# Token and weight loads in pieces, two heads of a chunk per attention step, dummy products ahead of norms and routings

## What was changed

The tokens signal per tile and the first weight unit is loaded, rounded and split in four pieces of 512 KB; loads of constants, indexer keys and router weights are issued later. A step of the prompt attention now takes the two heads of one chunk, which lie in the two halves of the partitions, into two PSUM banks; TensorE adds the mask as a product of an identity with it in fp32r, the factor 1/8 is applied when q is copied, VectorE takes negated maxima straight from PSUM, and ScalarE's exponential reads PSUM. The sample attention's mask product is in fp32r too, and its maximum is negated in the reduction. Ahead of the waits for normed tiles (`warm`) and for the routing stand products whose results are not used. Core of the diff:

```diff
     index_step(NSEQ + 1)
-    for n in range(16):
-        qt, cc, par = n // 8, n // 2 % 4, n % 2
-        take(("attn", qt, cc, par), n % 4)
+    for n in range(18):
+        for par in range(2):
+            if n < 16:
+                take(("attn", n, par), 2 * (n % 2) + par)
         if n >= 2:
             take(("pturn", n - 2), 4 + n % 2)
             take(("pv", n - 2), 6 + n % 2)
-    for n in (16, 17):
-        take(("pturn", n - 2), 4 + n % 2)
-        take(("pv", n - 2), 6 + n % 2)
...
+        def first_lines():
+            return [slice(2 * i, 2 * i + 2) for i in range(KC // 2)]
+
         def high_part(act, d):
             key = PARTED[d]
-            wait_landed(act, key)
+            if d:
+                wait_landed(act, key)
             wait_let_go(act, HIGH_BEFORE[key])
-            for k in ([slice(0, 4), slice(4, 8)] if d == 0 else [slice(0, 8)]):
+            for i, k in enumerate(first_lines() if d == 0 else [slice(0, KC)]):
+                if d == 0:
+                    act.wait_ge(first_in[i], 16)
                 act.activation(rounded(key)[:, k], weights(key)[:, k], ACT.Copy).then_inc(high_ready, 1)
...
+                sp.dma_start(X[0:ROWS[t], t, :], token_rows(A["x_p"], A["x_s"], t)).then_inc(x_in[t], 16)
...
+                if (kind, u) == PARTED[0]:
+                    for i, k in enumerate(first_lines()):
+                        sp.dma_start(weights((kind, u))[:, k], unit_source(kind, u)[:, k]).then_inc(first_in[i], 16)
+                    continue
...
+            wait_landed(pool, PARTED[2])
...
+            ps = fill(("counts", L))
+            for i in range(5):
+                pe.matmul(ps[:, :], C["ident"], com[:, 0:512], start=True, stop=True)
             pe.wait_ge(chosen_ready, L + 1)
-            ps = fill(("counts", L))
...
+            def warm(ps, n):
+
+                for i in range(n):
+                    pe.matmul(ps[:, :], ident, com[:, 0:512], start=True, stop=True)
+
             def turn(name, count, then=None):
 
 
                 for t in range(3):
-                    if count is not None:
+                    if count is None:
+                        pe.wait_ge(x_in[t], 16)
+                    else:
+                        warm(fill((name, t, 0)), (6 if name == "x2" else 2, 2, 1)[t])
                         pe.wait_ge(x_ready, count + t + 1)
...
+                    if k % 2 == 0 and lines:
+                        lines(k // 2)
...
             def scores(n):
-                qt, cc, par = n // 8, n // 2 % 4, n % 2
-                nk, o = 128 * (qt + 1), 64 * (n % 2)
-                ps = fill(("attn", qt, cc, par))
-                for j in range(2):
-                    last = pe.matmul(ps[:, j * nk:(j + 1) * nk], qT[o:o + 64, 2 * cc + j, qt * 128:(qt + 1) * 128],
-                                     kT[o:o + 64, 2 * cc + j, 0:nk], start=True, stop=True)
-                last.then_inc(full(("attn", qt, cc, par)), 1)
+                qt, c = n // 8, n % 8
+                nk = 128 * (qt + 1)
+                banks = [fill(("attn", n, par)) for par in range(2)]
+                for par in range(2):
+                    own = slice(64 * par, 64 * par + 64)
+                    pe.matmul(banks[par][:, 0:nk], qT[own, c, qt * 128:(qt + 1) * 128], kT[own, c, 0:nk], start=True, stop=False)
+                if n == 0:
+                    pe.wait_ge(identr_ready, 1)
+                for par in range(2):
+                    pe.matmul(banks[par][:, 0:nk], single(identr), single(bias_p[:, qt, 0:nk]), start=False, stop=True)\
+                        .then_inc(full(("attn", n, par)), 1)
...
             scores(0)
             scores(1)
-            scores(2)
             for n in range(16):
-                qt, cc, par = n // 8, n // 2 % 4, n % 2
+                qt, c = n // 8, n % 8
                 pe.wait_ge(p_ready, n + 1)
                 ps = fill(("pturn", n))
                 for i in range(2 * (qt + 1)):
                     last = pe.transpose(ps[:, i * 128:(i + 1) * 128], P[:, n % 3, i * 128:(i + 1) * 128], ident)
                 last.then_inc(full(("pturn", n)), 1)
-                if n + 3 < 16:
-                    scores(n + 3)
+                if n + 2 < 16:
+                    scores(n + 2)
                 ps = fill(("pv", n))
                 wait_emptied(pe, "pturn", n)
-                for j in range(2):
-                    head = 2 * (2 * cc + j) + par
-                    for g in range(qt + 1):
-                        i = j * (qt + 1) + g
-                        last = pe.matmul(ps[64 * par:64 * par + 64, j * 128:(j + 1) * 128], V[:, g, head * 64:(head + 1) * 64],
+                for g in range(qt + 1):
+                    for par in range(2):
+                        i, head = par * (qt + 1) + g, 2 * c + par
+                        last = pe.matmul(ps[64 * par:64 * par + 64, 0:128], V[:, g, head * 64:(head + 1) * 64],
                                          PT[:, n % 2, i * 128:(i + 1) * 128], start=(g == 0), stop=(g == qt))
                 last.then_inc(full(("pv", n)), 1)
...
-                    pe.matmul(ps[:, 0:KEYS], rept[0:64, s % 2, :], bias_s[0:64, :], start=False, stop=True).then_inc(full(("sattn", s)), 1)
+                    pe.matmul(ps[:, 0:KEYS], single(rept[0:64, s % 2, :]), single(bias_s[0:64, :]), start=False, stop=True).then_inc(full(("sattn", s)), 1)
...
             turned("x0")
             high_part(act, 0)
+            act.dma_start(arena[:, 2 * D:2 * D + sum(ATTN_C.values())], A["c_attn"]).then_inc(attn_c_in, 16)
...
+                            act.activation(dst[:, :, t * 128:t * 128 + r], view, ACT.Copy, scale=HD ** -0.5 if i in (2, 3) else 1.0)\
+                               .then_inc(freed(("inturn", i, t)), 1)
...
+                    act.wait_ge(max_ready, 2 * n + 2)
+                    if n >= 3:
+                        wait_full(act, "pturn", n - 3)
                     c = 16 + 8 * (n % 3)
-                    for j in range(2):
-                        last = act.activation(P[:, n % 3, j * nk:(j + 1) * nk], P[:, n % 3, j * nk:(j + 1) * nk], ACT.Exp,
-                                              bias=small[:, c + 2 + j:c + 3 + j], scale=HD ** -0.5, accum_out=small[:, c + 4 + j:c + 5 + j])
-                    last.then_inc(exp_ready, 1)
+                    for par in range(2):
+                        ps = wait_full(act, "attn", n, par)
+                        act.activation(P[:, n % 3, par * nk:(par + 1) * nk], ps[:, 0:nk], ACT.Exp, bias=small[:, c + par:c + 1 + par],
+                                       accum_out=small[:, c + 4 + par:c + 5 + par]).then_inc(freed(("attn", n, par)), 1)
                 if m >= 0:
-                    qt, cc, par = m // 8, m // 2 % 4, m % 2
-                    o = 64 * (m % 2)
+                    qt = m // 8
                     ps = wait_full(act, "pv", m)
-                    copy(oT[o:o + 64, 2 * cc:2 * cc + 2, qt * 128:(qt + 1) * 128],
-                         ps[o:o + 64, 0:256].rearrange("p (c t) -> p c t", c=2)).then_inc(freed(("pv", m)), 1)
+                    copy(oT[:, m % 8, qt * 128:(qt + 1) * 128], ps[:, 0:128]).then_inc(freed(("pv", m)), 1)
...
+            for i, k in enumerate(first_lines()):
                 dve.wait_ge(high_ready, i + 1)
                 w = weights(PARTED[0])[:, k]
                 dve.tensor_tensor(single(w), w, rounded(PARTED[0])[:, k], ALU.subtract).then_inc(first_low_ready, 1)
...
+            dve.tensor_copy(single(identr), ident).then_inc(identr_ready, 1)
 
             def scale(n):
                 nk = 128 * (n // 8 + 1)
                 c = 16 + 8 * (n % 3)
-                dve.wait_ge(exp_ready, n + 1)
+                for par in range(2):
+                    wait_emptied(dve, "attn", n, par)
                 step(dve.reciprocal(small[:, c + 6:c + 8], small[:, c + 4:c + 6]))
                 view = P[:, n % 3, 0:2 * nk].rearrange("p (j k) -> p j k", j=2)
                 dve.tensor_tensor(view, view, small[:, c + 6:c + 8].unsqueeze(2).to_broadcast([128, 2, nk]), ALU.mult).then_inc(p_ready, 1)
 
             for n in range(16):
-                qt, cc, par = n // 8, n // 2 % 4, n % 2
-                nk = 128 * (qt + 1)
+                nk = 128 * (n // 8 + 1)
                 c = 16 + 8 * (n % 3)
-                ps = wait_full(dve, "attn", qt, cc, par)
-                if n >= 3:
-                    wait_full(dve, "pturn", n - 3)
-                view = P[:, n % 3, 0:2 * nk].rearrange("p (j k) -> p j k", j=2)
-                dve.tensor_tensor(view, ps[:, 0:2 * nk].rearrange("p (j k) -> p j k", j=2),
-                                  bias_p[:, qt, 0:nk].unsqueeze(1).to_broadcast([128, 2, nk]), ALU.add).then_inc(freed(("attn", qt, cc, par)), 1)
-                wait_emptied(dve, "attn", qt, cc, par)
-                step(dve.tensor_reduce(small[:, c:c + 2], view, AX, ALU.max))
```

(6 more changed lines are left out.)

## The program it belongs to

```python
def sparse_attend(q, k_sel, v_sel, valid):          # 16 heads of 64
    s = jnp.einsum('qhd,qshd->qhs', q, k_sel) * ATTN_HEAD_DIM ** -0.5
    p = jax.nn.softmax(jnp.where(valid[:, None, :], s, -jnp.inf), axis=-1)
    return jnp.einsum('qhs,qshd->qhd', p, v_sel)
...
for i in range(DEPTH):                              # the same for xs, the sample tokens
    mp = attention(xp, w_in_attn) @ w_out_attn if i == 0 else retention(xp, w_in_ret) @ w_out_ret
    xp = layer_norm(DEEPNORM_ALPHA * xp + mp, ln_gain[i, 0], ln_bias[i, 0])
    xp = layer_norm(DEEPNORM_ALPHA * xp + moe(xp, w_router, w_exp_gate[i], w_exp_up[i], w_exp_down[i]), ln_gain[i, 1], ln_bias[i, 1])
```

## Baseline

| what | value |
|---|---|
| median of 3 runs | 1239.7 us (1238.57 to 1240.75) |
| the profiled execution | 1238.49 us, span 1236.8 us |
| TensorE (PE) busy | 1104.4 us, 89% |
| VectorE (DVE) busy | 584.9 us, 47% |
| ScalarE (ACT) busy | 329.1 us, 27% |
| share of the chain that ended last: PE / DVE / DMA | 76% / 10% / 9% |
| PE waits for the norm's last step (L2228) | 19.9 us, 7 times, longest 8.4 us |
| PE waits for the first tokens | 12.8 us, once |
| PE waits for the routing ahead of the counts (L892) | 6.9 us in each layer |
| PE waits for expert weights (L944) | 10.8 us, 4 times |

### Profiler output for the unedited kernel

One profiled execution on the slowest core, in us unless ns is written; L12 is line 12 of the kernel. 1 busy time (PEld: TensorE's weight loads), 2 busy tenths in 40 slices (PEclk: granted clock), 3 DMA queues, 4 the chain that ended last, 5 costly groups with the idle time before them and its releaser, 6 DMA issues.

```text
span 1236.8 us, 14283 instructions
## 1 busy us (share of the span) xinstructions
PE 1104.4 (89%) x5410; PEld 662.1 (54%) x5410; DVE 584.9 (47%) x1113; ACT 329.1 (27%) x520; POOL 42.5 (3%) x77
## 2 busy tenths in 40 slices
PE   3999989779779999898799999999898799998992
PEld 2877656444544343433588865555776634343430
DVE  2667487461622332223876435576753512223325
ACT  3234435330411111112244322314531311111111
POOL 3000000000000000000000001011000000000000
PEclk8899986998789999999699999999999699999996
DMA  9223462385529999988133466898537589999961
GB/s 304 82 98 140 146 251 99 110 306 197 238 100 429 427 427 430 427 353 326 37 136 136 136 221 226 302 351 295 203 132 287 227 346 428 427 430 427 412 246 43
DMA packets 62793, 319.71 MB, mean 258 GB/s; under 512 B 4930, under 2 KB 4962, under 8 KB 50322
## 3 DMA queue, kind: packets, MB, share of 16 engines
q1 hardware_dynamic: 54290, 288.93, 59.3%
q0 software_dynamic: 8160, 28.80, 6.3%
q10 hardware_dynamic: 288, 1.23, 0.3%
HBM read 296.05 MB, written 22.89 MB: 258 GB/s over the span
## 4 chain that ended last, share of the span: by engine, by line
PE 76%; DVE 10%; DMA 9%; issue 2%; ACT 2%; SPq 0%; DVEq 0%; POOL 0%; ACTq 0%; POOLq 0%
PE bank L1105 29%; PE bank L944 16%; PE bank L973 7%; DMA ring<-in_w_exp_up 7%; PE bank L911 4%; PE bank L1362 2%; PE bank L1202 1%; PE bank L923 1%; PE bank L1081 1%; DMA ring<-in_w_in_attn 1%; PE bank L1229 1%; PE bank L1352 1%; PE bank L924 1%; PE bank L1377 1%; DVE Xt L2224 1%
## 5 line engine op out<-in xcount | busy, mean ns | idle before, releaser
L1105 PE MATMUL bank<-ring_parts,XTt_parts 128*128 128x512 f32 (+1 forms) x624 | 201.3, 402 | 7.7 <-DVE ring_parts L2060 7.1
L1105 PE MATMUL bank<-ring_parts 128*128 128x512 f32 x616 | 197.3, 397 | 0.0
L944 PE MATMUL bank<-ring,XTt 128*64 128x512 f32 x768 | 169.5, 598 | 12.8 <-DMA ring<-in_w_exp_up 10.8
L1105 PEld LDWEIGHTS bank<-ring_parts,XTt_parts 128*128 128x128 f32 x624 | 118.6, 194 | 39.5 <-issue 14.9
L1105 PEld LDWEIGHTS bank<-ring_parts 128*128 128x128 f32 x616 | 118.3, 193 | 26.1 <-issue 1.5
L944 PEld LDWEIGHTS bank<-ring,XTt 128*64 128x64 f32 x768 | 56.9, 138 | 122.4 <-issue 106.4
L1890 DVE TENSOR_TENSOR arena<-XTt,bank 128x512 f32<-128x512 f32 x16 | 17.1, 1072 | 210.2 <-PE bank L944 210.2
L973 PE MATMUL bank<-ring,arena 128*64 128x512 f32 x512 | 116.5, 608 | 0.0
L666 DVE TENSOR_TENSOR ring_parts<-ring,ring_parts 128x4096 fp32r<-128x4096 f32 x22 | 97.2, 4420 | 29.6 <-ACT ring_parts L661 29.4
L661 ACT ACTIVATE ring_parts<-ring 128x4096 fp32r<-128x4096 f32 (+1 forms) x24 | 83.3, 3476 | 13.9 <-DMA ring<-in_w_in_ret 6.9
L1515 ACT ACTIVATE arena<-bank 128x512 f32<-128x512 f32 (+6 forms) x123 | 56.4, 485 | 97.4 <-PE bank L1105 57.8
(11 more groups left out here) (256 smaller groups left out, 1279.5 us busy)
## 6 DMA issues: line engine op xcount, KB each, us to landing
ring<-in_w_exp_down SPq DMA_DIRECT2D x32, 2048.0 KB, 13.2
ring<-in_w_exp_up SPq DMA_DIRECT2D x32, 2048.0 KB, 16.0
ring<-in_w_exp_gate SPq DMA_DIRECT2D x16, 2048.0 KB, 12.5
arena<-in_w_exp_gate SPq DMA_DIRECT2D x16, 2048.0 KB, 17.7
ring<-in_w_in_ret SPq DMA_DIRECT2D x12, 2048.0 KB, 9.6
ring<-in_state_ret SPq DMA_DIRECT2D x16, 1024.0 KB, 6.8
out_state_s<-ring POOLq DMA_DIRECT2D x16, 1024.0 KB, 6.6
ring<-in_w_in_attn SPq DMA_DIRECT2D x7, 2048.0 KB, 8.4
```

The source lines that it names most:

```text
L944: last = pe.matmul(ps[64 * j:64 * j + 64, :], xs[:, k, x0:x0 + 64], w[:, k, :], start=(k == 0), stop=(k == KC - 1))
L1105: last = pe.matmul(ps[:, 0:width], x(t, a, k), w[c][:, k, 0:width], **at)
```

## Expected

TensorE was taken to carry the chain for most of the span, with the change acting on what holds it up. Gains of 10 + 8 + 6 + 5 = 29 us gave 1211 us, most likely between 1199 and 1225 us.

## Timing with the edit

The edit saved 1.1% of the run time.

The kernel after takes 1224.07 us (median of 4 runs, 1223.01 to 1225.27) against 1239.13 us before: a ratio of 0.9886, with a 95% interval from 0.9866 to 0.9905. About 15 us are won, half of the 29 us forecast; 1224 us lies just inside the range.

A forecast was written before the change was run, and what follows sets the result against it.

The forecast's parts named there:

- Start: Kernel start: first weight piece split by about 13 us, projection behind it TensorE's own work, about 10 us arriving at the end.
- Prompt attention: Prompt attention, second half: addition moves to TensorE, 0.3 to 0.5 us less per step at full clock, 8 us of the stage.
- a step paced by ScalarE: Prompt attention: ScalarE's two exponentials of 0.50 us stay, with their reads and copies, and so become the pace.
- The lower clock: Both attentions: TensorE, with less work, is granted the low clock; dummies overrun their waits; 35 us lost against 20 won.
- the slower end: Whole kernel: low clock through both attentions and overrunning dummies would give 1255 us; chance of slower 0.04.
- Sample attention: Sample attention, one serial chain: mask product of 0.48 us falls to a quarter, a negation goes; 0.7 us per sequence, 6 us.
- Unused products: Norms and routings: if dummies hold the clock, some 2 to 4 us at each; 5 us in all.
- the longest waits: Norms and routings: the longest idle stretches are only partly filled by the dummies, which limits their gain to 5 us in all.
- waits for weights: Experts behind norms and routings: their weights saturate the DMA afterwards, limiting the dummies' gain to 5 us in all.

## Review

### Why the prediction was wrong

**Main cause of the outcome.** 15 us were won instead of 29. The win is carried by the start: with the pieces, the tokens by tile and the postponed loads put alone into the old kernel, it took 10.9 us less (1228.86 against 1239.76 us). The shortfall is the prompt attention: the step now takes two PSUM banks for scores, four are set aside for them, and so scores are issued two steps ahead instead of three. With that, scaled probabilities, transposes, scores, mask, maxima and the next scaling follow one another in a ring of 3.25 us at the full clock, where the old step takes 2.66. Giving the scores six banks and three steps ahead (for which the turned probabilities and the products with V gave up one of their two banks each) took the stage from 57.3 to 45.8 us and the kernel to 1205.75 us. Taking one step of lookahead from the old kernel lengthened its stage from 53.2 to 76.9 us and the kernel to 1264.19 us in one run.

**Start: forecast 10 us, right.** The prediction had the first piece split by about 13 us and the projection behind it as TensorE's own work. The first product moved from 24.33 to 14.23 us, and the shift arrived at the end. How much of it the pieces, the tokens by tile and the later loads bring each, no run tells apart.

**Prompt attention: forecast 8 us won, 4.1 us lost; here the step failed.** The prediction moved VectorE's addition to TensorE, expected ScalarE's exponentials, reads and copies to become the pace, and so let the step fall to the work of its longest engine. That step failed: the pace was the ring of 3.25 us, which holds TensorE's and VectorE's work one after the other. The sizes were right: the addition went, the reductions are shorter, and two heads' scores of 256 keys take 0.63 us where they took 1.06. Products in different row groups of the array run at the same time, says the Trainium skill in "TensorE: Matmul & The Clock Gate", Part 3; these rows agree, though 0.63 us is more than half of 1.06. What was not looked at is how far ahead the queue of TensorE runs and how many banks that needs, though the diff shows it in two lines: a bank pair per step, and scores of n + 2 instead of n + 3. The ring also needs VectorE's order, in which the maxima of step n + 2 stand ahead of the scaling of step n + 1; whether the other order would open it was not tested.

With three ahead the size of the forecast is borne out: 45.8 against 53.2 us, 7.4 us won, at 2.24 us per step instead of 2.66. That a step paced by ScalarE had been forecast to fall by as much (0.3 to 0.5 us, and 0.42 measured) is luck. TensorE is busy for all of the 2.24 us and ScalarE for 1.79 us, and in the old step too TensorE was busy for all of the 2.66 us (VectorE 2.30, ScalarE 1.95). The step fell because scores went from 1.06 to 0.63 us and the products with V from 1.02 to 0.59 us, while the mask product added 0.43 us to TensorE.

**The lower clock: named, but as an unlikely way to the slower end.** The prediction spoke of the low clock through both attentions. The granted clock was 0.50 (1.2 GHz) from about 173.8 to 204.5 us before and from about 162.9 to 203.9 us after. With unused products ahead of the waits the clock stayed at 1.00 through the stage, which then took 49.2 instead of 57.3 us, in one run. So the clock and the ring act together: TensorE's part of the ring takes 2.80 us at the lower clock and 1.62 us at the full one. They are not two separate sums; with three steps ahead, about 27 us of the stage still ran at 0.50 and it took 45.8 us. The sample attention behind it stayed at 1.00 in both kernels.

**Sample attention: forecast 6 us, 4.6 measured.** The prediction let the mask product of 0.48 us fall to a quarter and a negation go, 0.7 us for each of 8 sequences. The mechanism was right, the size too large: a sequence fell by 0.58 us (7.11 to 6.53). The two terms do not make 0.7 either: three quarters of 0.48 us are 0.36 us, and the negation, with the gap ahead of it, is 0.19 us. On the chain the mask product went from 0.75 to 0.35 us, not to a quarter: it was two records of 481 ns and is one of 408 ns.

**Unused products: forecast 5 us, borne out in some places, not settled as a total.** The prediction let them hold the clock, so that the gather behind a routing takes 4.95 us and not 7.00. The gather behind the first routing fell from 7.00 to 5.01 us and the first stretch of the retention's projection from 22.86 to 20.21 us; both rose again, to 6.91 and 22.28 us, without the products. The gather behind the routing of layer 1 did not fall: 6.80 us before, 7.43 us with the products, 7.42 us without, though the norm and the routing ahead of it took 3.4 us less with them. There TensorE stood idle for 2.28 us between the unused products and those that count the tokens of each expert, and for 0.05 us in layer 0; the prediction had said that the longest waits would be filled only in part. The experts of layer 0 took part of the gain back: against the kernel without these products a lead of 6.1 us at one gather was 3.0 us two gathers later, 1.4 us of the loss in waits for weights, which the prediction had named, and 1.7 us in products that ran slower behind one, which it had not. The three stretches with norms won 3.7, 2.6 and 2.0 us against the kernel before. Less the 3.4 us that the experts of layer 1 lost, that comes near the 5 us, but by luck: the kernel without these products took 261.6 us in that stretch, as the kernel after did. The totals with and without these products (1224.07 and 1229.09 us) have overlapping intervals.

### What to carry to other kernels

A pipelined step has two limits: the longest work of one engine, and the length of the ring that its engines form divided by the number of steps the ring spans. Before a change that gives a step more buffers, count how many steps ahead the first engine may run afterwards; one step less can cost more than the work saved. A loop that is one ring shows in the chain of waits, which changes engine within each step while every engine has idle time in it.

### What the runs showed of the hardware

TensorE's clock can stay low while the profile shows the engine without a gap. In the kernel with scores issued three steps ahead it is busy for 26.70 of 26.70 us at a granted clock of 0.50, and only then goes to 1.00; in the kernel before, it was busy for all of the stretch from 175.3 to 203.6 us, at 0.50 too. With four unused products of 512 columns ahead of the stage's first transposes and one of 256 columns in each later step, the clock was 1.00 throughout, in one run. The Trainium skill says in "TensorE: Matmul & The Clock Gate", Part 1, that the clock is low by default and that activity releases it: the run with these products agrees, while the 26.70 us without a gap stayed at the low level. Why, and why the clock returned when it did, no run here tells apart.

Executions of one kernel differ together with the clock: without the unused products four of them took 1222.35, 1228.20, 1229.98 and 1231.63 us, at a mean granted clock of 0.936, 0.928, 0.925 and 0.926.
